# First pass of the MLP in a two-layer sequence model: the order of its projection, norm and first products by token parts

### What is the reference?

```python
for l in range(DEPTH):                     # DEPTH = 2, D_MODEL = 1024, D_FF = 4096
    ...                                    # norm, input projection, three token mixers -> y_lat
    x = x + g1 * (y_lat @ w_out[l])
    x = x + g2 * sq_relu_mlp(modulate(rmsnorm(x, norm2_g[l]), sh2, sc2), mlp_w1[l], mlp_w2[l])
return rmsnorm(x, final_g)

def sq_relu_mlp(h, w1, w2):
    return jnp.square(jax.nn.relu(h @ w1)) @ w2
```

### What does the change do?

In the first pass of each layer the work goes by parts. TensorE projects part one, then three tiles of part two, sums part one, projects the other five and sums part two. VectorE adds part one, then six tiles of part two, then scales part one with the last two adds between, and then scales part two. ScalarE puts the factor and shifts of part one ahead of the end of part two's squares. The first products of f = 0 to 7 are done for part one, then for part two, and from f = 8 on for both in turn. The projections of the first pass take banks 0 to 3 in the new order, and the sums banks 4 and 5. Passes two and three keep their order. The arithmetic is the same.

```diff
     def last_n(l, p):
         return len(PASSES[l][p][2]) - 1
 
+    def w1_order(l, p):
+
+        ns = len(PASSES[l][p][2])
+        if p > 0 or ns < 2:
+            return [(f, s) for f in range(32) for s in range(ns)]
+        return [(f, s) for s in range(ns) for f in range(8)] + [(f, s) for f in range(8, 32) for s in range(ns)]
+
+    def op_bank(l, p, k, s):
+
+        return (s * 8 + k) % 4 if p == 0 else (k * len(PASSES[l][p][2]) + s) % 4
+
+    def s2_bank(p, s):
+        return 4 + s if p == 0 else s
+
 
     def sync_program(e):
         e.dma_start(out=CST, in_=cst_d).then_inc(*d_cst.landed())
...
 
             passes = PASSES[l]
 
-            def out_proj(p, ks):
+            def out_proj(p, ks, parts=None):
                 subs = passes[p][2]
                 for k in ks:
                     for s, (t0, n, _) in enumerate(subs):
-                        b = (k * len(subs) + s) % 4
+                        if parts is not None and s != parts:
+                            continue
+                        b = op_bank(l, p, k, s)
                         take(b, v_mlp, 'xo', l, p, k, s)
                         chain(ps(b * 512, n), [(WO[:, g, k * 128:(k + 1) * 128], Y[:, g, t0:t0 + n]) for g in range(8)]).then_inc(*pe_mlp.up('op', l, p, k, s))
 
-            def sums2(p):
+            def sums2(p, parts=None):
                 for s, (t0, n, _) in enumerate(passes[p][2]):
+                    if parts is not None and s != parts:
+                        continue
                     o = t0 - passes[p][0]
                     e.wait_ge(*a_mlp.at('sq2', l, p, s))
-                    take(s, a_mlp, 'ln2', l, p, s)
-                    chain(ps(s * 512, n), [(ONESb, H2[:, k, o:o + n]) for k in range(8)]).then_inc(*pe_mlp.up('s2', l, p, s))
+                    take(s2_bank(p, s), a_mlp, 'ln2', l, p, s)
+                    chain(ps(s2_bank(p, s) * 512, n), [(ONESb, H2[:, k, o:o + n]) for k in range(8)]).then_inc(*pe_mlp.up('s2', l, p, s))
 
             def after(p, f):
 
...
 
             e.wait_ge(*d_wo.at(l, 1))
             e.wait_ge(*ended(l))
-            out_proj(0, range(8))
-            sums2(0)
+            out_proj(0, range(8), 0)
+            out_proj(0, range(3), 1)
+            sums2(0, 0)
+            out_proj(0, range(3, 8), 1)
+            sums2(0, 1)
             for p, (p0, pn, subs) in enumerate(passes):
                 ns = len(subs)
-                for f in range(32):
+                for at_, (f, s) in enumerate(w1_order(l, p)):
+                    t0, n, _ = subs[s]
                     u = f // 4
                     i = (sum(len(PASSES[m]) for m in range(l)) + p) * NU + u
-                    if f % 4 == 0:
+                    if f % 4 == 0 and s == 0:
                         e.wait_ge(*d_ring[i % NR].at(l, p, u))
-                    for s, (t0, n, _) in enumerate(subs):
-                        b = (f * ns + s) % 4
-                        take(b, a_mlp, 'rl', l, p, f, s)
-                        if f == 0:
-                            e.wait_ge(*a_mlp.at('h2', l, p, s, 7))
-                        chain(ps(b * 512, n), [(v3(RING[i % NR], 512)[:, k, f % 4 * 128:f % 4 * 128 + 128], H2[:, k, t0 - p0:t0 - p0 + n]) for k in range(8)]).then_inc(*pe_mlp.up('w1', l, p, f, s))
-                    if p > 0:
+                    take(at_ % 4, a_mlp, 'rl', l, p, f, s)
+                    if f == 0:
+                        e.wait_ge(*a_mlp.at('h2', l, p, s, 7))
+                    chain(ps(at_ % 4 * 512, n), [(v3(RING[i % NR], 512)[:, k, f % 4 * 128:f % 4 * 128 + 128], H2[:, k, t0 - p0:t0 - p0 + n]) for k in range(8)]).then_inc(*pe_mlp.up('w1', l, p, f, s))
+                    if p > 0 and s == ns - 1:
                         after(p - 1, f)
                 for q in range(4):
                     for f in range(32):
...
 
             passes = PASSES[l]
 
-            def taken(p, ks):
+            def taken(p, ks, parts=None):
                 subs = passes[p][2]
                 for k in ks:
                     for s, (t0, n, s_) in enumerate(subs):
+                        if parts is not None and s != parts:
+                            continue
                         x = XT[p % 2][:, k, t0 - passes[p][0]:t0 - passes[p][0] + n]
                         e.wait_ge(*pe_mlp.at('op', l, p, k, s))
                         if k == 0 and s == 0:
                             e.wait_ge(*d_xt[p % 2].at(l, p))
-                        stt(x, ps((k * len(subs) + s) % 4 * 512, n), MOD[:, l, 16 + k, s_:s_ + 1], x, ALU.mult, ALU.add).then_inc(*v_mlp.up('xo', l, p, k, s))
+                        stt(x, ps(op_bank(l, p, k, s) * 512, n), MOD[:, l, 16 + k, s_:s_ + 1], x, ALU.mult, ALU.add).then_inc(*v_mlp.up('xo', l, p, k, s))
 
             def scaled(key, p, s, k, A):
 
...
                     e.wait_ge(*a_fin.at('rs', p, j))
                     stt(OT[j % 2], OT[j % 2], SS[:, 2 + j % 2:3 + j % 2], FG, ALU.mult, ALU.mult).then_inc(*v_fin.up('y', p, j))
 
-            taken(0, range(8))
-            norm2(0)
+            taken(0, range(8), 0)
+            taken(0, range(6), 1)
+            for k in range(8):
+                scaled('2', 0, 0, k, A2[:, l])
+                if k < 2:
+                    taken(0, [6 + k], 1)
+            for k in range(8):
+                scaled('2', 0, 1, k, A2[:, l])
             for p, (p0, pn, subs) in enumerate(passes):
                 ns = len(subs)
-                for f in range(32):
-                    for s, (t0, n, _) in enumerate(subs):
-                        t = TM[(f * ns + s) % 2][:, 0:n]
-                        e.wait_ge(*a_mlp.at('rl', l, p, f, s))
-                        tt(a1t(l, f, t0 - p0, n), t, t, ALU.mult).then_inc(*v_mlp.up('a', l, p, f, s))
-                    if p > 0:
+                for at_, (f, s) in enumerate(w1_order(l, p)):
+                    t0, n, _ = subs[s]
+                    t = TM[at_ % 2][:, 0:n]
+                    e.wait_ge(*a_mlp.at('rl', l, p, f, s))
+                    tt(a1t(l, f, t0 - p0, n), t, t, ALU.mult).then_inc(*v_mlp.up('a', l, p, f, s))
+                    if p > 0 and s == ns - 1:
                         after(p - 1, f)
                 for q in range(4):
                     for kt in range(2):
...
                     e.wait_ge(*v_mlp.at(*rsu))
                 rsu = ('n' + key, l, p, len(passes[p][2]) - 1, 7)
                 rs = RS[:, o:o + n]
-                act(rs, ps((s if key == '2' else 4 + s) * 512, n), AF.Ln, bias=EPSC[:, 0:1], scale=1.0 / D).then_inc(*a_mlp.up('ln' + key, l, p, s))
+                act(rs, ps((s2_bank(p, s) if key == '2' else 4 + s) * 512, n), AF.Ln, bias=EPSC[:, 0:1], scale=1.0 / D).then_inc(*a_mlp.up('ln' + key, l, p, s))
                 e.wait_ge(*a_mlp.at('ln' + key, l, p, s))
                 act(rs, rs, AF.Exp, scale=-0.5).then_inc(*a_mlp.up('rs' + key, l, p, s))
 
...
             for p in range(2):
                 t0, n, _ = passes[p]
                 e.dma_start(out=XT[p][:, :, 0:n], in_=xs_d[:, :, t0:t0 + n]).then_inc(*d_xt[p].landed(l, p))
-            norm2a(0)
-            norm2b(0)
+            squares('2', 0, 0, range(8))
+            squares('2', 0, 1, range(4))
+            factors('2', 0, 0)
+            squares('2', 0, 1, range(4, 6))
+            for k in range(8):
+                if k < 2:
+                    squares('2', 0, 1, [6 + k])
+                shifted('2', 0, 0, k)
+            factors('2', 0, 1)
+            for k in range(8):
+                shifted('2', 0, 1, k)
             for p, (p0, pn, subs) in enumerate(passes):
                 ns = len(subs)
-                for f in range(32):
-                    for s, (t0, n, _) in enumerate(subs):
-                        i = f * ns + s
-                        e.wait_ge(*pe_mlp.at('w1', l, p, f, s))
-                        if i >= 2:
-                            e.wait_ge(*v_mlp.at('a', l, p, (i - 2) // ns, (i - 2) % ns))
-                        elif p > 0:
-                            e.wait_ge(*v_mlp.at('a', l, p - 1, 31, last_n(l, p - 1)))
-                        act(TM[i % 2][:, 0:n], ps(i % 4 * 512, n), AF.Relu).then_inc(*a_mlp.up('rl', l, p, f, s))
-                    if p > 0:
+                order = w1_order(l, p)
+                for i, (f, s) in enumerate(order):
+                    n = subs[s][1]
+                    e.wait_ge(*pe_mlp.at('w1', l, p, f, s))
+                    if i >= 2:
+                        e.wait_ge(*v_mlp.at('a', l, p, *order[i - 2]))
+                    elif p > 0:
+                        e.wait_ge(*v_mlp.at('a', l, p - 1, 31, last_n(l, p - 1)))
+                    act(TM[i % 2][:, 0:n], ps(i % 4 * 512, n), AF.Relu).then_inc(*a_mlp.up('rl', l, p, f, s))
+                    if p > 0 and s == ns - 1:
                         after(p - 1, f)
                 if p + 1 < len(passes):
                     norm2a(p + 1)
```

### What did one profiled run look like?

One profiled execution on the slowest core, in us unless ns is written; L12 is line 12 of the kernel. 1 busy time (PEld: TensorE's weight loads), 2 busy tenths in 40 slices (PEclk: granted clock), 3 DMA queues, 4 the chain that ended last, 5 costly groups with the idle time before them and its releaser, 6 DMA issues.

```text
span 2587.9 us, 42817 instructions; the slowest of 8 cores (2557.8 to 2587.9 us)
## 1 busy us (share of the span) xinstructions
PE 2068.7 (80%) x14718; PEld 1179.0 (46%) x14718; DVE 1147.5 (44%) x1914; ACT 1049.2 (41%) x2034; POOL 382.3 (15%) x443
## 2 busy tenths in 40 slices
PE   4467348988865899999998815898885599999996
PEld 3133125554432556666654302565443266665543
DVE  5252666634552432432421466664455342352342
ACT  1352677743331422422521577774332331341231
POOL 0123411222230000000001242122322000000000
PEclk8689669998967899999999856999996799999998
DMA  9999376553314122432453308664411422233352
GB/s 206 223 124 137 58 74 75 62 57 41 41 17 147 66 99 74 146 139 82 147 119 76 39 1 85 73 70 54 50 18 17 154 98 82 82 135 132 102 187 81
DMA packets 173728, 237.44 MB, mean 92 GB/s; under 512 B 66192, under 2 KB 141008, under 8 KB 161232
## 3 DMA queue, kind: packets, MB, share of 16 engines
q0 software_dynamic: 141968, 87.25, 27.2%
q1 hardware_dynamic: 22192, 120.19, 13.8%
q10 hardware_dynamic: 9360, 27.26, 3.1%
HBM read 285.76 MB, written 60.82 MB: 134 GB/s over the span
## 4 chain that ended last, share of the span: by engine, by line
PE 69%; DVE 9%; ACT 7%; issue 7%; DMA 5%; POOL 2%; DVEq 1%; ACTq 0%; POOLq 0%; SPq 0%
PE psum L436 43%; PE psum L851 18%; DMA AW<-ada_w 2%; DMA XT<-xs 2%; ACT BUF L1328 2%; DVE IM L879 1%; PE psum L672 1%; ACT GRS L1328 1%; PE psum L706 1%; DVE IM L868 1%; DVE GSC L868 1%; DMA ST<-x 1%; DVE GZ L876 1%; PE psum L700 1%; ACT H L1328 1%
## 5 line engine op out<-in xcount | busy, mean ns | idle before, releaser
L436 PE MATMUL psum<-H,RING 128*128 128x384 bf16 (+2 forms) x2816 | 480.7, 333 | 21.8 <-ACT H L1328 21.8
L436 PEld LDWEIGHTS psum<-H,RING 128*128 128x128 bf16 x2816 | 277.0, 98 | 220.9 <-issue 29.2
L851 PE MATMUL psum<-A1Y,RING 128*128 128x384 bf16 (+2 forms) x2112 | 359.3, 331 | 6.2 <-DVE XT L876 6.2
L876 DVE SCALAR_TENSOR_TENSOR XT<-psum,MOD,XT 128x384 f32<-128x384 f32 (+2 forms) x176 | 103.7, 625 | 510.3 <-PE psum L851 403.7
L1328 ACT ACTIVATE TM<-psum 128x384 f32<-128x384 f32 (+2 forms) x352 | 175.7, 500 | 299.4 <-PE psum L436 158.2
L851 PEld LDWEIGHTS psum<-A1Y,RING 128*128 128x128 bf16 x2112 | 206.2, 98 | 156.7 <-issue 11.5
L868 DVE TENSOR_TENSOR A1Y<-TM 128x384 bf16<-128x384 f32 (+2 forms) x264 | 149.5, 570 | 190.9 <-ACT TM L1328 190.3
L868 DVE TENSOR_TENSOR GSC<-psum,CB 128x1024 bf16<-128x1024 f32 x108 | 131.8, 1220 | 205.4 <-PE psum L652 130.3
L1328 ACT ACTIVATE H<-XT 128x384 bf16<-128x384 f32 (+2 forms) x88 | 42.5, 525 | 304.7 <-DVE XT L876 304.7
L436 PE MATMUL psum<-BUF,WO 128*128 128x384 bf16 (+2 forms) x704 | 129.6, 348 | 39.7 <-DVE XT L876 33.3
L851 PE MATMUL psum<-A1X,RING 128*128 128x384 bf16 (+2 forms) x704 | 121.7, 331 | 0.0
(11 more groups left out here) (218 smaller groups left out, 3288.8 us busy)
## 6 DMA issues: line engine op xcount, KB each, us to landing
RING<-w1s SPq DMA_DIRECT2D x48, 1024.0 KB, 4.9
RING<-w2s SPq DMA_DIRECT2D x48, 1024.0 KB, 5.0
AW<-ada_w POOLq DMA_DIRECT2D x24, 1024.0 KB, 16.9
w1s<-mlp_w POOLq DMA_DIRECT2D x16, 1024.0 KB, 51.4
w2s<-mlp_w POOLq DMA_DIRECT2D x16, 1024.0 KB, 15.1
XT<-xs ACTq DMA_DIRECT2D x5, 3072.0 KB, 25.1
xs<-XT ACTq DMA_DIRECT2D x3, 3072.0 KB, 14.1
ST<-x SPq DMA_DIRECT2D x16, 512.0 KB, 6.3
```

The costliest lines, as they stand in the source:

```text
L436: inst = e.matmul(out, lhsT=lhsT, rhs=rhs, start=(i == 0), stop=(i == len(pairs) - 1))
L851: inst = e.matmul(ps(b * 512, n), lhsT=v3(RING[i % NR], 256)[:, f % 16, kt * 128:(kt + 1) * 128], rhs=a1t(l, f, t0 - p0, n), start=(f == 0 ...
L876: return e.scalar_tensor_tensor(out=out, in0=in0, scalar=sc, in1=in1, op0=op0, op1=op1)
```

### How long did it take before?

| | |
|---|---|
| time, median | 2597.36 us |
| profiled execution, its own time | 2589.44 us |
| its span (slowest core) | 2587.9 us |
| TensorE matmul busy | 2068.7 us (80%) |
| VectorE busy | 1147.5 us (44%) |
| ScalarE busy | 1049.2 us (41%) |
| chain that ended last, by engine | PE 69%; DVE 9%; ACT 7%; issue 7%; DMA 5% |

### What was predicted before the run?

TensorE's waits for the norm in each layer's first pass were taken to bound the kernel there. Gains of 7.5 us (layer 0) and 8 us (layer 1), together about 15, led to 2583 us, 14 under 2597; range 2572 to 2598.

### What happened to the run time?

Run time went down by 0.62%.

The changed kernel takes 2580.24 us (median of six executions) against 2596.7 us. The ratio, which leaves out the executions in which the cores of one die ran slower at a lower clock (one of six after, two of six before), is 0.9938, with a 95% interval of 0.9918 to 0.9958: 0.6% less, or 10.9 to 21.3 us. The profiled execution took 2583.49 us, with a span of 2581.9 us on core 1.

What follows compares the result with a forecast made beforehand.

Steps and rivals of the forecast that it cites:

- Its sum, 7.5 + 8 = 15.5 us: First passes: layer 0 gains 5 + 2.5 = 7.5 us, layer 1 4 + 4 = 8 us, together about 15 us.
- TensorE's waits for the norm bound this stretch, and the wait for the load of the residual stays.: First passes: TensorE idles 14.5 us in layer 0, 12.1 us in layer 1; the 28 us load wait stays.
- The first product of part one comes 5 us earlier in layer 0 and 4 us in layer 1.: First passes: part one's norm hides behind part two's projection, so its first product starts 5 and 4 us earlier.
- That whole shift counts for the end.: First passes: the 5 and 4 us enter the gain whole, with part two's shifts 7.2 and 6.0 us after part one's.
- Four products, not eight, fit in: First passes: with four free banks and relus behind part two's shifts, TensorE does four part-one products, then stands.
- Three more chains in the wait: First passes: three more products than before lie in the shadow of part two's shifts, 2.5 us in layer 0, 4 in layer 1.
- The low-clock stretches stay as they are.: First passes: low-clock stretches after TensorE's gaps stay about as before; the first product took 2.72 us against 1.46.
- The strongest way to the other side: First passes: all eight part-one products run at low clock, costing 10 + 7 = 17 us against 15, 2599 us; no separate chance.
- Rings and later passes follow unchanged.: After the first passes: rings and later passes should follow unchanged; no gain or loss was put on them.

Runs made afterwards that it cites:

- the norm by parts alone: Changed kernel's projection, adds, factors and shifts by parts, but first products in the old order; against the kernel before, ratio 0.9974 (0.9956 to 0.9991).
- the new order of the first products alone: Kernel before, its projection and norm kept; only part one's first eight first products moved ahead of part two's; ratio 0.9969 (0.9954 to 0.9985).

### Why was the prediction right, and which of its terms missed?

The prediction gave 2583 us (2572 to 2598) and the kernel takes 2580.24 us; it forecast 14 us less, and the interval of the measured gain is 10.9 to 21.3 us. Its sum, 7.5 + 8 = 15.5 us, was called about 15 and then 14. The main cause is shown: in the first pass of each layer TensorE stands less for the norm, and does products in the wait that is left. Its wait for the norm's results fell from 26.9 to 9.1 us over both layers, a new wait for a relu of 3.8 to 6.7 us came in, and the time from the landing of the residual to the first of the second products fell by 5.6 us in layer 0 and 8.1 us in layer 1, 13.7 us. With the norm by parts alone these fell by 6.0 us, with the new order of the first products alone by 8.4 us. The mechanism was the predicted one, but three terms of the sum missed, and that the total came out close is in part luck: what two of them lost, the third, which was not in the sum, gave back.

Point by point:

- *TensorE's waits for the norm bound this stretch, and the wait for the load of the residual stays.* Right. TensorE's wait for the norm was 26.8 to 26.9 us on every core, and the stretch got shorter as it fell; the adds still waited 28.96 us for the load in layer 0 (28.02 us before).
- *The first product of part one comes 5 us earlier in layer 0 and 4 us in layer 1.* Right: 5.1 and 4.6 us (medians over the cores).
- *That whole shift counts for the end.* This term was mis-sized. Part two's last shift came only 3.5 and 3.1 us earlier, 6.6 us in place of the 9 in the sum. The prediction kept the distance from the first product to the last shift at 7.2 and 6.0 us, as before; it grew to 8.7 and 7.4 us. In the kernel before, ScalarE had made the factors of both parts ahead of all shifts; now part two's Ln and Exp stand between the parts (0.67 and 0.63 us), and VectorE waits 2.01 us for them where in the kernel before it had waited 0.37 us, and for ScalarE's shift:

```profile
843.78 1.41 DVE L876 SCALAR_TENSOR_TENSOR TN<-XT,A,RS 128x512 f32<-128x512 f32 x2 [0.37 <-ACT H L1328]
```

- *Four products, not eight, fit in, since four banks are free and the first relu stands behind part two's shifts.* Right in its effect, and shown: with eight banks and nothing else changed TensorE runs eight chains through, and layer 0's stretch gets another 5.0 us shorter. The same run shows that four is what the kernel uses, not all that is free: banks 4 to 7 could be taken as they were.
- *Three more chains in the wait are worth 2.5 us in layer 0 and 4 us in layer 1.* Right in layer 0 as a number of chains. In layer 1 they began at the low clock. On the profiled core the weight loads were 0.32 us apart for the first 5.7 us, not 0.16, and by an estimate from these spacings some 3.5 of the four were done when part two was ready, worth about 3.3 us instead of 4. On two other cores it was the same; on five all four were done, worth 3.9 us, but TensorE then stood 0.9 to 1.2 us and began the fifth product some 0.3 us later behind the last shift than it had begun part two's before.
- *The low-clock stretches stay as they are.* Right in layer 0, where the clock of the 12 us behind the last shift is 0.85 both times; wrong in layer 1, where it went from 0.85 to 1.00. That is 0.15 x 12 = 1.8 us that the prediction did not have, and by luck it made up for most of what the two other terms had lost.
- *The strongest way to the other side: all eight products of part one run at the low clock, which costs 17 us against a gain of 15.* The low clock came in part, the cost did not. In layer 1 only the first products ran low, inside the wait, where it costs next to nothing, and the clock was 1.00 behind the last shift. In layer 0, on the profiled core, the first four took 5.32 us in place of the 3.65 us that they took with matmuls put in ahead of them, and from the fifth on it went on at 0.50 for another 5.45 us; the clock was back before part two's products. Over the cores layer 0 lost 0.15 x 12 = 1.8 us to it by the median, as much as before the change.

```profile
854.35:859.80 5.45, 5.45 (x26) 3.78 (x27) 2.34 (x6) 1.64 (x6) 0.00 (x0) 0.50 0.00 0
859.80:866.00 6.20, 6.20 (x34) 3.11 (x32) 2.24 (x4) 1.95 (x4) 0.00 (x0) 0.99 0.00 1
```

- *Rings and later passes follow unchanged.* Right as far as it was looked at: behind layer 1's stretch both kernels take 440.2 to 440.3 us on every core.

With these terms the account closes within half a microsecond, from the earlier last shift, the chains beyond the one of before, and the clock. Layer 0: 3.5 + 2.55 + 0 = 6.0 us, against 5.6 us, where 2.55 us are three chains of about 0.85 us, by estimate two thirds of the 1.30 us of a chain over 384 tokens. Layer 1: 3.1 + 3.3 + 1.8 = 8.2 us, against 8.1 us. It closes for the runs as well: with the order of the first products alone layer 0 had 0.3 + 2.55 + 1.8 = 4.6 us against 4.2 us, and with the norm by parts alone 3.35 us against 3.3 us. This split is worked out, not measured term by term. Measured by itself is the clock, with added matmuls that nothing reads (1.7 us in layer 0), and the number of chains on the three cores that kept a clock of 0.86 with eight banks: four more chains made layer 0's stretch 3.1 us shorter there, 114.6 against 117.7 us.

The halves therefore do not simply add. In layer 0 they give 3.3 + 4.2 = 7.5 us apart and 5.6 us together: with the order alone TensorE stood 1.4 to 2.1 us after the fourth chain and the clock of the next 12 us was 1.00, with both it stood 3.8 to 5.5 us and the clock was 0.85. In layer 1 they give 2.7 + 4.2 = 6.9 us apart and 8.1 us together, in part because the clock of 0.79 behind the wait, which costs 0.7 us against the 0.85 of before, is there only with the norm alone; the rest, 0.5 us, is within the scatter of the cores.

### What carries over to other kernels?

When work of part one is put into TensorE's wait for part two, three things have to be counted: how much earlier the *last* input of part two is ready (not the first product of part one), how many products fit by the number of free banks, and which clock the products behind the wait will find. The second was the cheapest to raise here: four more banks, with no other work moved, gave 5.0 us in layer 0's stretch, nearly what the whole change gave there (in layer 1's 0.6 us by the median). Compare such kernels from a common event on every core: the start of the stretch lay 7 us later in the second profile, and of a gain of 13.7 us the two spans showed 6.0.

### What did the runs show of the hardware?

- The low clock behind a wait has a price: filling TensorE's two waits of 2.19 and 3.81 us with matmuls that nothing reads brought the granted clock in the 12 us behind the last shift from 0.85 to 1.00 and made the stretch 1.7 us shorter, while that shift ended where it did (35.87 against 35.66 us after the residual's landing).
- Real work can do the same: with the order of the first products alone changed, four chains ran in the wait in place of one, and the clock behind it was 1.00 on all eight cores in both layers; in the kernel before, with one chain and waits of 5.35 and 3.27 us behind it, it was 0.77 to 0.88, and with the norm by parts alone, with one chain and waits of 4.8 to 7.8 us, 0.74 to 0.87.
- The length of the last wait alone does not say which clock follows: with eight banks TensorE stood 2.2 to 2.5 us behind the eight chains of layer 0 on seven cores, and the clock of the 12 us behind the last shift was 0.86 on three of them and 1.00 on four.
- At the low clock the weight loads of matmuls over 384 columns were 0.32 us apart, at the high one 238 of them took 38.67 us, 0.1625 us each. The granted clock was 0.50 over the first and 1.00 over the second (layer 1 of the changed kernel, read up to 2100 us):

```profile
2060.69 0.15 PEld L450 LDWEIGHTS psum<-H,RING 128*128 128x128 bf16 x1 [0.17 <-issue]
2061.01 0.15 PEld L450 LDWEIGHTS psum<-H,RING 128*128 128x128 bf16 x1 [0.17 <-issue]
2061.33 38.67 PEld L450 LDWEIGHTS psum<-H,RING 128*128 128x128 bf16 x238 [0.17 <-issue]
...
2055.90:2061.30 5.40, 5.40 (x18) 2.57 (x17) 3.58 (x7) 3.79 (x8) 0.00 (x0) 0.50 0.00 0
2061.40:2072.00 10.60, 10.60 (x67) 6.39 (x66) 5.75 (x11) 5.67 (x13) 0.00 (x0) 1.00 0.01 2
```

  The Trainium skill (TensorE: Matmul & The Clock Gate, section "Wait — 56ns, not 53.3ns?") puts back-to-back matmuls N/1.2 GHz apart when cold and N/2.4 GHz plus about 2.5 ns when warm. For 384 columns that is an estimate of 320 and 162.5 ns; the trace agrees, with 0.32 us and 38.67/238 = 0.1625 us.
